# Moving the final-norm passes and the state copies inside each iteration of a hybrid encoder layer

### What does this kernel compute?

```python
def rmsnorm(x, g):
    xf = x.astype(jnp.float32)
    y = xf * lax.rsqrt(jnp.mean(xf * xf, axis=-1, keepdims=True) + EPS)
    return (y * g).astype(x.dtype)

def hgrn2_chunkwise(q, k, v, log_f, S0, block):
    ...
    b = jnp.cumsum(log_f, axis=2)
    b_last = b[:, :, -1]
    q_dec = q * jnp.exp(b)
    k_inv = k * jnp.exp(-b)
    k_end = k * jnp.exp(b_last[:, :, None] - b)
    att = jnp.einsum('bnthd,bnshd->bnhts', q_dec, k_inv)
    att = jnp.where(causal, att, 0.0)
    o_intra = jnp.einsum('bnhts,bnshv->bnthv', att, v)
    dS = jnp.einsum('bnshd,bnshv->nbhdv', k_end, v)
    decay = jnp.moveaxis(jnp.exp(b_last), 1, 0)
    def step(S, inp):
        dec, ds = inp
        return dec[..., None] * S + ds, S
    S_fin, S_start = lax.scan(step, S0, (decay, dS))
    o_inter = jnp.einsum('bnthd,nbhdv->bnthv', q_dec, S_start)
    ...

def mixer_layer(...):
    mod = jax.nn.silu(c) @ w_ada + b_ada
    shift, scale, gate = jnp.split(mod, 3, axis=-1)
    h = rmsnorm(x, norm_g) * (1.0 + scale[:, None]) + shift[:, None]
    z = h @ w_in          # 1024 -> 3584: u | v | gate A | q | f | i | gate B
    ...
    v = layernorm(v, ln_v_g, ln_v_b)
    sp = jnp.einsum('gij,bnjgc->bnigc', Wm, vr) + ...
    a_out = u * sp * jax.nn.silu(ga)
    fg = lb + (1.0 - lb) * jax.nn.sigmoid(fb)
    o, S_fin = hgrn2_chunkwise(jax.nn.silu(qb), 1.0 - fg, vf, jnp.log(fg), S0, block)
    o = rmsnorm(o, gnorm_g)
    b_out = o * jax.nn.silu(gb)
    x = x + gate[:, None] * (jnp.concatenate([a_out, b_out], axis=-1) @ w_out)
    return x, S_fin, v

def final_norm(x, c, g_final, w_ada_f, b_ada_f):
    mod = jax.nn.silu(c) @ w_ada_f + b_ada_f
    shift, scale = jnp.split(mod, 2, axis=-1)
    return rmsnorm(x, g_final) * (1.0 + scale[:, None]) + shift[:, None]
```

### What does the change do?

The `dve_fin` passes (multiply of the final norm) leave their places behind the masks: number 0 goes ahead of the last `bn_stats`, 1 and 2 behind state updates 1 and 3, 3 between the last two masks. In iterations that are not `late`, the masks come ahead of the input-norm passes `dve_xm` and `dve_h` of tile 2. The bf16 copies of the decayed states leave GpSimd and are made by ScalarE, four activations of 128x128 each with the decay as the scale, between its other work. GpSimd's additions `pool_y` move forward, and `pool_rst2` goes ahead of `pool_rsv`. ScalarE's squares `act_sq` come behind, not ahead of, the tanh of their step.

```diff
@@ -103,7 +103,7 @@
     DEC = sb("DEC", [128, 2, 8, 4])
     JUNK = sb("JUNK", [128, D], BF16)
     GF = sb("GF", [128, D]); SHF = sb("SHF", [128, D])
-    BM = sb("BM", [128, 512], BF16); BMS = sb("BMS", [128, 64], BF16); NHALF = sb("NHALF", [128, 4])
+    BM = sb("BM", [128, 512], BF16); BMS = sb("BMS", [128, 64], BF16); NHALF = sb("NHALF", [128, 4]); ZC = sb("ZC", [128, 1])
     PAR = sb("PAR", [128, 64]); SC = sb("SC", [128, 8, 6], BF16)
     CT = PAR[:, 0:48].rearrange("p (k b) -> p k b", b=6); LBL = PAR[:, 48:56].rearrange("p (a h) -> p a h", a=2)
     LNVG, GN = PAR[:, 56:60], PAR[:, 60:64]
@@ -741,25 +741,53 @@
         T = GR[p].T
         nc.scalar.activation(RS[:, h % 2, 0:T], RS[:, h % 2, 0:T], AF.Exp, scale=-0.5)._wait_ge(s_rl.sem, s_rl.at(p, h)).then_inc(s_re.sem, 1)
 
+    def act_sbf(act, p, n):
+
+        if not live(p) or n >= GR[p].nblk:
+            return
+        if n == 0 and p > 0:
+            act.wait_ge(s_o.sem, s_o.done(p - 1))
+        if GR[p].smp:
+            act.wait_ge(d_smp.sem, 64)
+            nc.scalar.activation(SBF[:, n, :, :], SSM[n], AF.Copy).then_inc(s_sbf.sem, 1)
+            return
+        if p % 4 == 0 and n == 0:
+            act.wait_ge(s_set.sem, 1)
+            nc.scalar.activation(SBF[:, 0, :, :], ZC[:].unsqueeze(1).broadcast_to([128, 4, 128]), AF.Copy).then_inc(s_sbf.sem, 1)
+            return
+        S, dec = before(p, n)
+        if n == 1:
+            act.wait_ge(s_dec.sem, s_dec.done(p))
+        act.wait_ge(s_st8.sem, s_st8.at(p, n - 1) if n else s_st8.done(p - 1))
+        for h in range(4):
+            i = nc.scalar.activation(SBF[:, n, h, :], S[:, h, :], AF.Copy, scale=dec[:, h:h + 1])
+        i.then_inc(s_sbf.sem, 1)
+
     def act_iter(act, it):
         g, p, q = it, it - 1, it - 2
         for t in range(4):
             act_sq2(act, q, t)
         late = it % 4 == 1 and it > 1
+        act_sbf(act, p, 0)
         act_f(act, g, 0)
         act_vh(act, g)
         for h in (1, 2, 3):
+            act_f(act, g, h)
             if not late:
                 act_sq(act, g + 1, h - 1)
-            act_f(act, g, h)
+            act_sbf(act, p, h)
         act_cast_f(act, it, 1)
         for h in range(4):
             act_q(act, g, h)
             if h == 1:
                 act_cast_f(act, it, 3)
+            if h != 1:
+                act_sbf(act, p, 4 + (h + 1) // 2)
         act_cast_f(act, it, 5)
         for h in range(4):
             act_gb(act, g, h)
+            if h == 0:
+                act_sbf(act, p, 7)
             if h == 1:
                 act_cast_f(act, it, 7)
         act_cast_f(act, it, 9)
@@ -820,19 +849,25 @@
         act_f(act, g, 3)
         for h in (0, 1):
             act_q(act, g, h)
+            act_sbf(act, p, h + 1)
         for h in (2, 3):
             act_q(act, g, h)
         act_gb(act, g, 0)
         act_gb(act, g, 1)
+        act_sbf(act, p, 3)
+        act_sbf(act, p, 4)
         act_sq2(act, q, 0)
         act_gb(act, g, 2)
         act_gb(act, g, 3)
         act_sq2(act, q, 1)
         act_ga(act, g, 0)
         act_ga(act, g, 1)
+        act_sbf(act, p, 5)
+        act_sbf(act, p, 6)
         act_sq2(act, q, 2)
         act_ga(act, g, 2)
         act_ga(act, g, 3)
+        act_sbf(act, p, 7)
         act_sq2(act, q, 3)
         act_ln(act, g, 0)
         act_ln(act, g, 1)
@@ -853,6 +888,8 @@
         act_kk(act, g, 3)
         act_e(act, g, 2)
         act_e(act, g, 3)
+        act_sbf(act, g, 0)
+        act_sbf(act, g, 1)
         act_sq2(act, p, 0)
         for k in range(4):
             act_wos(act, k)
@@ -1138,6 +1175,8 @@
         sq = it // 4 if it % 4 == 1 and it > 1 else -1
         dve_cast_w(dve, it, 1)
         for t in range(4):
+            if t == 3:
+                dve_fin(dve, q, 0)
             dve_bn(dve, g, t)
         dve_nb(dve, g)
         dve_cast_w(dve, it, 2)
@@ -1147,6 +1186,10 @@
             dve_wout(dve, sq, 1)
         for n in range(4):
             dve_st(dve, p, n)
+            if n == 1:
+                dve_fin(dve, q, 1)
+            if n == 3:
+                dve_fin(dve, q, 2)
             if late:
                 dve_wout(dve, sq, 2 + n)
         dve_cast_f(dve, it, 0)
@@ -1170,21 +1213,20 @@
             dve_cast_f(dve, it, 4)
             dve_modr(dve, it, 0)
             dve_st(dve, p, 7)
+        dve_att(dve, p, 0)
+        if not late:
             dve_xm(dve, g + 1, 2)
+        dve_cast_f(dve, it, 6)
+        dve_att(dve, p, 1)
+        if not late:
             dve_h(dve, g + 1, 2)
-        dve_att(dve, p, 0)
-        dve_cast_f(dve, it, 6)
-        dve_fin(dve, q, 0)
-        dve_att(dve, p, 1)
-        dve_fin(dve, q, 1)
         dve_att(dve, p, 2)
+        dve_fin(dve, q, 3)
         dve_cast_f(dve, it, 8)
         dve_cast_w(dve, it, 4)
         dve_att(dve, p, 3)
         dve_modr(dve, it, 1)
-        dve_fin(dve, q, 2)
         dve_cast_f(dve, it, 10)
-        dve_fin(dve, q, 3)
         dve_modr(dve, it, 2)
         dve_vf(dve, g)
         dve_cast_w(dve, it, 5)
@@ -1316,25 +1358,6 @@
             pool.wait_ge(d_shf.sem, 16 * NSEQ + 32 if GR[q].smp else 16 * (q // 4 + 1))
         nc.gpsimd.tensor_tensor(xr(q, t), xr(q, t), SHFS if GR[q].smp else SHF[:], ALU.add)._wait_ge(s_fin.sem, s_fin.at(q, t)).then_inc(s_y.sem, 1)
 
-    def pool_sbf(pool, p, n):
-
-        if not live(p) or n >= GR[p].nblk:
-            return
-        if n == 0 and p > 0:
-            pool.wait_ge(s_o.sem, s_o.done(p - 1))
-        if GR[p].smp:
-            pool.wait_ge(d_smp.sem, 64)
-            nc.gpsimd.tensor_copy(SBF[:, n, :, :], SSM[n]).then_inc(s_sbf.sem, 1)
-            return
-        if p % 4 == 0 and n == 0:
-            nc.gpsimd.memset(SBF[:, 0, :, :], 0.0).then_inc(s_sbf.sem, 1)
-            return
-        S, dec = before(p, n)
-        if n == 1:
-            pool.wait_ge(s_dec.sem, s_dec.done(p))
-        pool.wait_ge(s_st8.sem, s_st8.at(p, n - 1) if n else s_st8.done(p - 1))
-        nc.gpsimd.tensor_tensor(SBF[:, n, :, :], S[:], dec.unsqueeze(2).broadcast_to([128, 4, 128]), ALU.mult).then_inc(s_sbf.sem, 1)
-
     def pool_so(pool, p):
 
         if live(p) and GR[p].smp:
@@ -1380,28 +1403,24 @@
     def pool_iter(pool, it):
         g, p, q = it, it - 1, it - 2
         pool_cast_w(pool, it, 1)
+        pool_rst2(pool, q)
         pool_rsv(pool, g)
-        pool_rst2(pool, q)
         pool_cast_w(pool, it, 2)
         late = it % 4 == 1 and it > 1
         if it == NP - 1:
             pool.wait_ge(d_ht[0].sem, d_ht[0].done(NP - 1))
             pool.wait_ge(d_ht[3].sem, d_ht[3].done(NP - 1))
             nc.gpsimd.memset(XU[0:64, 0:2, :], 0.0).then_inc(s_xz.sem, 1)
-        for n in range(3):
-            pool_sbf(pool, p, n)
+        pool_y(pool, q, 0)
         if not late:
             pool_rstd(pool, g + 1, 0)
         pool_cast_w(pool, it, 3)
-        for n in range(3, 8):
-            pool_sbf(pool, p, n)
         pool_so(pool, p)
         pool_cast_w(pool, it, 4)
-        pool_y(pool, q, 0)
         pool_y(pool, q, 1)
+        pool_y(pool, q, 2)
         if not late:
             pool_rstd(pool, g + 1, 1)
-        pool_y(pool, q, 2)
         pool_y(pool, q, 3)
         pool_cast_w(pool, it, 5)
         if late:
@@ -1428,8 +1447,6 @@
     def pool_tail(pool):
         g, p, q = NP, NP - 1, NP - 2
         pool_rsv(pool, g)
-        for n in range(8):
-            pool_sbf(pool, p, n)
         pool_so(pool, p)
         pool_rst2(pool, q)
         pool_y(pool, q, 0)
@@ -1440,8 +1457,6 @@
         pool_y(pool, q, 3)
         for h in range(4):
             pool_kq(pool, g, h)
-        pool_sbf(pool, g, 0)
-        pool_sbf(pool, g, 1)
         pool_so(pool, g)
         for t in range(2):
             pool_rst2t(pool, p, t)
@@ -1459,6 +1474,7 @@
         nc.gpsimd.memset(ONESM[:], 1.0 / 128.0)
         nc.gpsimd.memset(EPSC[:], EPS)
         nc.gpsimd.memset(NHALF[:], -0.5)
+        nc.gpsimd.memset(ZC[:], 0.0)
         nc.gpsimd.memset(ONEC, 1.0).then_inc(s_set.sem, 1)
         pool.wait_ge(s_bm.sem, 1)
         nc.gpsimd.memset(BM[:, 0:512:64], 0.0)
```

### What does the profiler show before the change?

One profiled execution on the slowest core, in us unless ns is written; L12 is line 12 of the kernel. 1 busy time (PEld: TensorE's weight loads), 2 busy tenths in 40 slices (PEclk: granted clock), 3 DMA queues, 4 the chain that ended last, 5 costly groups with the idle time before them and its releaser, 6 DMA issues.

```text
span 1402.0 us, 21349 instructions; the slowest of 8 cores (1383.2 to 1402.0 us)
## 1 busy us (share of the span) xinstructions
PE 1182.3 (84%) x6657; PEld 552.7 (39%) x6786; DVE 1020.8 (73%) x1459; ACT 741.6 (53%) x1261; POOL 769.1 (55%) x565
## 2 busy tenths in 40 slices
PE   2487775999999998999999989999999899997531
PEld 0133322444444443444444434444444444454310
DVE  1555538596969789888878897979797979676524
ACT  3035335556565655665656465656564665654421
POOL 0126403375758475666667566757575757665522
PEclk9998978999999999999999999999999999998765
DMA  9785675535342555253525653434246453331452
GB/s 293 227 273 160 176 198 171 148 120 138 98 128 90 158 184 148 91 141 113 138 76 148 206 168 82 149 98 155 71 153 182 156 136 123 77 121 31 132 157 81
DMA packets 157729, 199.62 MB, mean 142 GB/s; under 512 B 107306, under 2 KB 111402, under 8 KB 156596
## 3 DMA queue, kind: packets, MB, share of 16 engines
q1 hardware_dynamic: 157308, 197.16, 47.6%
q10 hardware_dynamic: 312, 1.10, 0.3%
HBM read 137.35 MB, written 35.45 MB: 123 GB/s over the span
## 4 chain that ended last, share of the span: by engine, by line
PE 39%; DVE 25%; issue 14%; DMA 11%; POOL 7%; ACT 2%; SPq 1%; DVEq 0%; POOLq 0%; ACTq 0%
PE bank L271 39%; DVE ST L1062 5%; DVE X L1020 4%; DMA X<-w_adaf 2%; DMA WOG<-w_ada 2%; POOL MIXA L1357 2%; DVE SG L1070 2%; DVE ATT L1031 2%; DVE MIXB L1106 2%; DVE XU L968 2%; DVE KI L1082 2%; DVE KT L1105 2%; DVE XU L976 2%; POOL SBF L1336 1%; DVE E L1096 1%
## 5 line engine op out<-in xcount | busy, mean ns | idle before, releaser
L271 PE MATMUL bank<-HT,Win 128*128 128x512 bf16 (+1 forms) x2655 | 594.1, 373 | 25.4 <-DVE WOG L952 5.5
L271 PEld LDWEIGHTS bank<-HT,Win 128*128 128x128 bf16 x2720 | 248.7, 99 | 306.6 <-issue 42.6
L271 PE MATMUL bank<-Win,HT 128*128 128x512 bf16 (+1 forms) x1009 | 239.3, 386 | 23.7 <-DMA HT<-XU 18.9
L1336 POOL TENSOR_TENSOR SBF<-ST,DEC 128x512 bf16<-128x512 f32 x124 | 184.5, 1492 | 50.8 <-DVE ST L1062 39.3
L1317 POOL TENSOR_TENSOR X<-X,SHF 128x1024 f32<-128x1024 f32 x64 | 166.5, 2612 | 77.1 <-DVE X L1020 77.1
L1062 DVE SCALAR_TENSOR_TENSOR ST<-ST,DEC,bank 128x128 f32<-128x128 f32 x496 | 138.5, 339 | 48.9 <-PE bank L271 39.4
L271 PE MATMUL bank<-WOG,MIXA 128*128 128x512 bf16 x512 | 134.6, 402 | 30.7 <-DVE WOG L1010 15.6
L271 PEld LDWEIGHTS bank<-Win,HT 128*128 128x128 bf16 (+1 forms) x1040 | 101.5, 99 | 139.6 <-issue 31.9
L1368 POOL TENSOR_TENSOR KI<-TH,EI 128x512 bf16<-128x512 f32 (+1 forms) x68 | 94.5, 1389 | 98.1 <-ACT EI L708 94.8
L1357 POOL TENSOR_TENSOR MIXA<-SG,KI 128x512 bf16<-128x512 f32 (+1 forms) x68 | 99.8, 1485 | 70.8 <-DVE KI L1082 70.8
L271 PE MATMUL bank<-WOG,MIXB 128*128 128x512 bf16 x495 | 125.7, 386 | 1.1 <-issue 0.2
(11 more groups left out here) (142 smaller groups left out, 1507.8 us busy)
## 6 DMA issues: line engine op xcount, KB each, us to landing
X<-xp SPq DMA_DIRECT2D x64, 512.0 KB, 6.6
yp<-X SPq DMA_DIRECT2D x64, 512.0 KB, 2.8
XU<-xp SPq DMA_DIRECT2D x63, 512.0 KB, 5.8
XU<-w_out SPq DMA_DIRECT2D x24, 512.0 KB, 4.6
X<-w_ada SPq DMA_DIRECT2D x8, 1024.0 KB, 8.5
X<-w_adaf SPq DMA_DIRECT2D x8, 1024.0 KB, 8.7
X<-w_in SPq DMA_DIRECT2D x6, 1024.0 KB, 14.5
WOG<-w_in SPq DMA_DIRECT2D x5, 1024.0 KB, 14.9
```

Source lines behind the costliest of these rows:

```text
L271: return nc.tensor.matmul(out, lhsT, rhs, start=start, stop=True, skip_group_check=True)
L1336: nc.gpsimd.tensor_tensor(SBF[:, n, :, :], S[:], dec.unsqueeze(2).broadcast_to([128, 4, 128]), ALU.mult).then_inc(s_sbf.sem, 1)
```

### What were the times without the change?

| | before |
|---|---|
| time, median of 3 runs | 1400.01 us (1396.4 to 1404.67) |
| profiled execution | 1404.02 us, span of the slowest core 1402.0 us |
| TensorE matmuls (PE) | 1182.3 us, 84% |
| VectorE (DVE) | 1020.8 us, 73% |
| ScalarE (ACT) | 741.6 us, 53% |
| GpSimd (POOL) | 769.1 us, 55% |
| bf16 state copies on POOL, L1336 | 124 of 128x512, 1492 ns each, 184.5 us |
| final norm, multiply on DVE, L1020 | 64 of 128x1024, 1896 ns each, 120.0 us |
| final norm, addition on POOL, L1317 | 64 of 128x1024, 2612 ns each, 166.5 us |
| state update on DVE, L1062 | 496 of 128x128, 339 ns each, 138.5 us |
| chain of waits that ended last | PE 39%, DVE 25%, issue 14%, DMA 11%, POOL 7%, ACT 2% |

### What happened to the run time?

Run time went up by 3.5%.

The change made the kernel slower: 1448.74 us (1446.54 to 1451.68, 4 runs) against 1399.46 us for the kernel before, a ratio of 1.035 with a 95% interval of 1.0312 to 1.0387.

A forecast was written before the change was run, and what follows sets the result against it. TensorE was taken to bound a steady iteration (busy 68.58 of 72.10 us). Removing 2.5 to 3 us of waits and adding 0.5 to 1.5 gave about 1.6 us in each of 14 iterations, 22 us: 1378 us, range 1353 to 1403.

The forecast's parts named there:

- What bounds the second half: Second half: TensorE waits 2.0 and 1.1 us for VectorE's u and spatial passes, held up by two final-norm passes.
- GpSimd loses about 12 us of copies per iteration and was no bound: GpSimd's list: about 12 us of copies leave it per iteration, and it was not taken to limit the kernel.
- The price of the copies: First half: eight copies of four activations add about 8.5 us to ScalarE's 41 us; TensorE waits 0.5 to 1.5 us.
- the slack of the last state update: First half: 2.6 us between the last state update and the matmul needing its bank, expected to be used up.
- the root released by the third square: First half: the third square, which releases the input norm, was expected over 3 us later.
- The part behind the last full iteration: The tail of the kernel, expected to stay as it was.
- The slower case that was named: First half: the state-update and copy handshake and late input norm cost 4 us or more per iteration, about 1414 us.

### Why was the prediction wrong?

The forecast was 1378 us; the kernel took 1448.7 us. The main cause is a collision that the forecast did not price: the change brings GpSimd's additions of the final norm (128x1024, 2.3 us each) forward into the first half of each iteration, where they hold VectorE's passes with two inputs in SBUF. With those additions alone held back until the last state update, and all else of the change in place, the kernel took 1405.2 us, so 43.5 of the 49.3 us hang on their place, the clock lost behind the waits included.

The sum was: 2.5 to 3 us of TensorE's waits removed per iteration, 0.5 to 1.5 us of new waits for the state updates from ScalarE's copies, net 1.6 us in each of 14 iterations.

- What bounds the second half was read rightly. The waits for u and the spatial product fell from 33.1 to 1.7 us over 300 to 1240 us, 2.4 us for each of 13 iterations.
- The step that failed is "GpSimd loses about 12 us of copies per iteration and was no bound", which put the additions at nothing in their new place. The busy time fell, but the place of what is left was never looked at. In the kernel before, 1.2 us of small steps stood behind the root for the layer norm; now an addition does. The bias of four columns that is released by that root went from 0.16 to 2.29 us. ScalarE needs it for VH, the normalised v, and TensorE waited 2.10 us for VH. The next root, that of the input norm, and the first input-norm pass met the same way: 3.37 us, and then up to 1.5 us of TensorE's wait at a state update. The block could be seen before the change, in the second half, where a final-norm pass took 3.00 us beside an addition and 1.27 us alone.
- Moving the first addition behind the root of the input norm took the VH wait away in regular iterations and brought the time to 1433.2 us; the waits for the state update grew by nearly as much, and most of the gain was the clock, 0.99 and not 0.97. Holding it until the first input-norm pass was done brought 1426.7 us, with the block on the next pass instead. Only behind the last state update did it cost little.
- The clock was not in the sum at all. In the changed kernel the granted clock fell from 1.00 to 0.68 over the 5.3 us behind a wait of 2.11 us, and over 300 to 1240 us it was 0.97 and not 0.99, about 20 us.
- The price of the copies was of the right kind: the slack of the last state update was used up (with the additions held back, TensorE waited 5.3 us for state updates over 13 iterations, where 0.5 to 1.5 us in each had been forecast), and the root released by the third square came about 3.8 us later (20.7 us into an iteration with the additions held back, 16.9 before). Four activations took 1.28 us, not 1.05. But the price depends on what VectorE does behind them. With the copies alone on ScalarE and VectorE's order unchanged, the kernel took 1423.4 us, 24 us more than before; with VectorE's order moved too and the additions held back, 5 us more.
- The three iterations that reload the output weights, and those behind them, were given no cost of their own; they hold 28.1 of the 38.2 us by which twelve iterations grew. The final-norm pass ahead of the last layer-norm statistics needs its root, and in the iteration behind each reload VectorE waits for it, 2.98 us in one row of the changed kernel; VH, and TensorE for up to 5.84 us, wait behind it. With VectorE's new order alone the kernel took 1399.4 us: each steady iteration won 1.1 us in spite of a wait of 0.81 us for VH, and the three behind a reload lost 2.0 to 4.4 us each.
- The part behind the last full iteration was to stay as it was and grew by 3.4 us (123.9 to 127.3 us in the two profiles). No run takes this apart.
- The slower case that was named (the handshake of copies and state updates costing 4 us or more) gave 1414 us. It was nearer in direction, yet its mechanism would leave the additions out, and with them held back the loss is 5 us.

The Trainium skill, page "SBUF — State Buffer", section "Who interferes with whom", says that a VectorE instruction with two SBUF inputs contends with a GpSimd instruction that reads SBUF. The Trainium skill, same page, section "SBUF: two separate sides", says that whichever of the two starts first gets the shared pair of ports for its whole instruction. The traces agree: the bias took 0.16, 0.99 or 2.29 us with nothing, a copy of 1.04 us or an addition of 2.3 us ahead of it. The Trainium skill, same page, section "Who interferes with whom", also says that a VectorE instruction with at most one SBUF input does not contend outside the two-port modes; the trace agrees: the state update, whose other input is a PSUM bank, took 1.12 us beside an addition and 1.11 without.

What stays open: how the loss that is left with the additions held back (5 us by the medians, 4 to 12 us by the interval of the ratio) divides between the iterations at and behind a reload, the copies and the second-half waits that came back (17.6 us). In its profile the six ordinary iterations of the twelve are together 4.3 us shorter than before, the three reloading ones 0.4 us longer and the three behind them 5.6 us longer. That was read from the trace and not run apart.

### What carries over to other kernels?

Before an instruction is moved to another place in GpSimd's list, look at what VectorE is released by just ahead of it. Here a GpSimd pass of 2.3 us right behind a small step that releases VectorE made the released instruction, which reads two SBUF tensors, as long as itself, though it has only four columns. When work is taken off an engine, what moves up into the gap is part of the change and wants its own price. And two halves of a change can hide each other's cost: here the copies alone cost 24 us, VectorE's order alone nothing, and both with the additions held back 5 us.

### What did the runs show of the hardware?

- A 128x4 VectorE instruction took 0.99 or 2.29 us when a GpSimd instruction of 1.04 or 2.34 us had begun 0.06 to 0.07 us ahead of it, and 0.16 us when none had. So small a start decided who held whom for the full length.
- It works the other way too. A GpSimd step of 128x3 took 0.93 us beside a final-norm pass that VectorE had begun ahead of it, and 0.19 us where VectorE was free.
- In the profile of the changed kernel, TensorE waited 2.10 to 2.25 us for VH nine times from 300 to 1240 us. Behind five of these waits sixteen matmuls took 5.28 to 5.30 us (granted clock 0.68 or 0.69 in the three stretches that were read), and behind the other four 3.61 us (1.00 in the two that were read).
